# One full 128 by 128 score product per chunk in place of two partial ones, in a gated linear recurrence layer

**Trace summary.** The page is one execution under the profiler, slowest core; times in us unless marked ns, Lnnn a source line. Parts: engine busy times, 40 slices in busy tenths (PEclk is TensorE's granted clock), DMA queues, the critical chain, the costliest instruction groups (busy, mean ns, idle before and its releaser), DMA issues.

```text
span 1270.2 us, 29216 instructions; the slowest of 8 cores (1260.4 to 1270.2 us)
## 1 busy us (share of the span) xinstructions
PE 1170.9 (92%) x9320; PEld 654.7 (52%) x9320; DVE 833.7 (66%) x1488; ACT 732.8 (58%) x1235; POOL 668.0 (53%) x524
## 2 busy tenths in 40 slices
PE   0489999999999999999679999999999999979995
PEld 0246666666665666665535555544444444434442
DVE  0247777777777777777727666266776767775775
ACT  1476766777777677777424555366666666641222
POOL 2035767777766677777827667012222222124877
PEclk9999999999999999999879999999999999999998
DMA  9943444443330221231173653031311104020443
GB/s 162 268 89 46 68 68 68 68 68 60 47 52 14 35 35 35 35 52 35 35 166 95 195 159 108 10 68 35 67 35 34 35 2 83 2 84 30 154 166 117
DMA packets 21604, 94.66 MB, mean 75 GB/s; under 512 B 3280, under 2 KB 3536, under 8 KB 17744
## 3 DMA queue, kind: packets, MB, share of 16 engines
q0 software_dynamic: 10368, 55.71, 24.8%
q1 hardware_dynamic: 11088, 37.09, 8.7%
HBM read 123.33 MB, written 16.78 MB: 110 GB/s over the span
## 4 chain that ended last, share of the span: by engine, by line
PE 78%; DMA 9%; POOL 4%; DVE 3%; ACT 3%; issue 3%; DVEq 0%; ACTq 0%; SPq 0%; POOLq 0%
PE pair L728 11%; PE bank L755 9%; PE bank L796 8%; PE pair L532 8%; PE pair L543 8%; PE pair L558 8%; PE pair L521 8%; DMA sb_oT<-xT 3%; PE pair L813 3%; DMA sb_arena<-x 3%; PE pair L826 2%; PE bank L571 2%; DMA sb_oT<-ada_w 1%; POOL sb_arena L347 1%; DMA sb_arena<-hg_w_out 1%
## 5 line engine op out<-in xcount | busy, mean ns | idle before, releaser
L728 PE MATMUL pair<-sb_arena,sb_oT 128*128 128x512 bf16 x1024 | 230.6, 387 | 4.2 <-DMA sb_arena<-hg_w_out 4.2
L362 POOL TENSOR_TENSOR sb_arena<-sb_arena,sb_den 128x512 f32<-128x512 f32 x64 | 66.6, 1040 | 279.8 <-DVE sb_den L1349 279.8
L728 PEld LDWEIGHTS pair<-sb_arena,sb_oT 128*128 128x128 bf16 x1024 | 101.7, 99 | 127.1 <-issue 13.8
L1327 DVE TENSOR_TENSOR sb_arena<-sb_arena 128x1024 bf16<-128x1024 bf16 x124 | 92.6, 747 | 70.1 <-ACT sb_arena L1077 69.8
L1077 ACT ACTIVATE sb_arena<-pair 128x1024 bf16<-128x1024 f32 x124 | 126.6, 1021 | 20.6 <-PE pair L813 17.5
L347 POOL TENSOR_TENSOR sb_arena<-sb_arena 128x1024 f32<-128x1024 f32 x32 | 83.9, 2623 | 84.6 <-ACT sb_arena L1044 84.6
L521 PE MATMUL pair<-sb_hT,sb_arena 128*128 128x512 bf16 x512 | 123.2, 384 | 5.0 <-ACT sb_hT L897 4.8
L543 PE MATMUL pair<-sb_hT,sb_arena 128*128 128x512 bf16 x512 | 124.3, 387 | 3.1 <-DVE sb_arena L1169 3.1
L558 PE MATMUL pair<-sb_arena,sb_hT 128*128 128x128 bf16 x2048 | 124.8, 221 | 2.0 <-DMA sb_arena<-hg_w_qv 2.0
L532 PE MATMUL pair<-sb_hT,sb_arena 128*128 128x512 bf16 x512 | 123.6, 385 | 2.1 <-ACT sb_arena L907 2.1
L204 POOL TENSOR_TENSOR sb_arena<-sb_arena 128x512 f32<-128x512 f32 x64 | 67.2, 1050 | 107.9 <-DVE sb_arena L1178 103.1
(11 more groups left out here) (117 smaller groups left out, 2078.8 us busy)
## 6 DMA issues: line engine op xcount, KB each, us to landing
out<-sb_arena SPq DMA_DIRECT2D x32, 512.0 KB, 3.3
sb_oT<-ada_w POOLq DMA_DIRECT2D x12, 1024.0 KB, 15.0
sb_arena<-sw_w_in POOLq DMA_DIRECT2D x9, 1024.0 KB, 9.5
sb_arena<-hg_w_fz POOLq DMA_DIRECT2D x16, 512.0 KB, 8.8
sb_arena<-hg_w_qv POOLq DMA_DIRECT2D x16, 512.0 KB, 6.8
sb_arena<-x SPq DMA_DIRECT2D x16, 512.0 KB, 7.7
sb_arena<-out SPq DMA_DIRECT2D x16, 512.0 KB, 4.3
sb_oT<-xT POOLq DMA_DIRECT2D x3, 2048.0 KB, 42.8
```

Of the source, the lines that this page charges most:

```text
L728: mm = pe.matmul(banks[(tt % 2) * 2 + nb], oT[:, e, tt * 128:(tt + 1) * 128], w[:, nb * 512:(nb + 1) * 512], start=(e == 0), stop=(e == 15))
L1327: dve.tensor_tensor(p_, p_, Mk[o % 2][:, 1 - b, :, :].rearrange("p h t -> p (h t)"), ALU.mult).then_inc(pm1_ok, 1)
```

**Starting point.**

- time, median of 3 runs: 1267.4 us (1266.75 to 1268.82)
- span of the profiled execution, slowest core: 1270.2 us (other cores 1260.4 to 1268.1)
- mean granted TensorE clock, all cores: 0.978 to 0.984 of full speed
- TensorE busy with products: 1170.9 us (92% of the span), 9320 products
- weight loads: 654.7 us (52%)
- VectorE, ScalarE, GpSimd busy: 833.7, 732.8, 668.0 us

**Reference program.**

```python
def step(S, xs):
    q_, k_, v_, b_ = xs
    b_last = b_[..., -1, :]
    inter = jnp.einsum('bhtk,bhkv->bhtv', q_ * jnp.exp(b_), S)
    rel = jnp.where(causal, b_[..., :, None, :] - b_[..., None, :, :], -jnp.inf)
    decay = jnp.exp(rel)
    scores = jnp.einsum('bhtk,bhsk,bhtsk->bhts', q_, k_, decay)
    intra = jnp.einsum('bhts,bhsv->bhtv', scores, v_)
    k_dec = k_ * jnp.exp(b_last[..., None, :] - b_)
    S = S * jnp.exp(b_last)[..., None] + jnp.einsum('bhsk,bhsv->bhkv', k_dec, v_)
    return S, inter + intra
```

**Change tried.** For each chunk of a unit, the kernel before makes two products: all 128 keys against the last 64 queries, then the first 64 keys against the first 64 queries. The kernel after makes one product of all 128 keys against all 128 queries. The lower left quarter of each chunk's scores, which the mask doesn't read, is now written to PSUM and left there. The mask, the semaphores and the order of the groups stay as they were.

```diff
         def pe_Sc(U):
...
             if U > 0:
                 pe.wait_ge(pm_ok, U)
             for c in range(4):
-                c0 = c * 128
-                pe.matmul(banks[4][:, c0 + 64:c0 + 128], k_[:, c0:c0 + 128], q_[:, c0 + 64:c0 + 128], start=True, stop=True)
-            for c in range(4):
-                c0 = c * 128
-                mm = pe.matmul(banks[4][0:64, c0:c0 + 64], k_[:, c0:c0 + 64], q_[:, c0:c0 + 64], start=True, stop=True)
+                csl = slice(c * 128, (c + 1) * 128)
+                mm = pe.matmul(banks[4][:, csl], k_[:, csl], q_[:, csl], start=True, stop=True)
             mm.then_inc(sc_ps, 1)
```

**Predicted.** TensorE was taken to bound the recurrence layer. Saving 15.4 us on scores, less 1 us for four units at the last head and 2 us for groups reaching waits early, left about 12.4 us: 1255 us, range 1251 to 1261 us.

**Outcome.** New time over old: 0.9959, so close to no change.

The kernel after takes 1264.2 us (median of 5 runs, 1263.0 to 1265.5) against 1268.8 us (1266.8 to 1269.9) for the kernel before in the same comparison: a ratio of 0.9959, 95% interval 0.9948 to 0.997. That is faster by 0.4%, about 5 us, where 12.4 us were forecast; the time lies above the range.

A forecast was written before the change was run, and what follows sets the result against it.

The forecast's parts named there:

- the price of the scores: Scores of each unit: eight products of 64 columns take 0.46 us, four of 128 columns 0.22 us, saving about 0.24 us.
- the 15.4 us of the sum: Scores in the recurrence layer: about 0.24 us saved a unit over 64 units, before deductions for time off the path.
- the path: Recurrence layer: TensorE bounds it, others keep about a quarter slack, so its saving comes off the end, about 12.4 us.
- That term: Recurrence layer: an estimated 2 us lost in places where a group now reaches its wait earlier than its releaser.
- The rival of a slower end: Recurrence heads: new waits cost clock, adding 26 us over 15 heads, ending near 1279 us; chance of slower 0.04.

**Why the prediction was right in the price and wrong in what reaches the end.**

**The main cause.** Only about half of what the change takes out of TensorE's queue shortens the kernel, because twice in a head of four units TensorE waits for keys that GpSimd scales, and the scores of two of the four units are made while such a wait is coming. With the full product only in the second and third unit of each head the kernel took 0.9959 of the time before, the same ratio as with the whole change; with it only in the first and fourth, 0.9998. In the kernel after, the distance from the transposes of the second unit to those of the third fell from 9.12 to 8.89 us and that from the third to the fourth from 8.94 to 8.77 us; the other two stayed at 8.6 and 8.9 us. There the saving went into waiting. Without the two waits a head takes 34.96 us with partial products and 34.08 us with full ones, 0.88 us less; the waits, read from the starts, grew from 0.62 to 1.13 us a head and took 0.51 us of it back.

**What was right: the price of the scores.** The prediction read from the distances between starts that eight products of 64 columns take 0.46 us and four of 128 columns 0.22 us, so 0.24 us a unit. The new group takes 0.22 us. A product of 64 columns with weights of its own thus takes 0.057 us of TensorE's queue, as much as one of 128 columns (0.055 us): halving the columns had saved nothing. Where GpSimd was made to scale the keys ahead of an output and of the states, so that TensorE hardly waits for them, a head with full products takes 34.12 us against 34.98 us with partial ones: 0.86 us for four units, 0.215 us each. Over 64 units that is 13.8 us, near the 15.4 us of the sum. The recurrence stage of those two kernels differs by 14.3 us.

**What failed: the path.** The prediction reasoned that TensorE was busy for 198.66 of 200 us and the others for 140 to 150 us, that they therefore had a quarter in hand, and that what leaves TensorE's queue comes off the end except for about 3 us, of which an estimated 2 us were for groups that now reach a wait before its releaser. That term was too small: of the 14.3 us by which full products shorten the stage where TensorE hardly waits, 6.4 us were lost here. Busy time doesn't show the loop that runs through all four engines. The keys of a head's first unit depend on a projection, then on ScalarE, VectorE and GpSimd in turn, 10.9 us from TensorE and back in the head that the chain of waits was read from; those of the second unit depend on the first unit's transposes, then on VectorE and GpSimd, and came 8.9 us behind them. Each of the other engines is free for a quarter of the stretch, yet the chain as a whole was a little longer than the work that TensorE had beside it, in the kernel before already. What TensorE did beside this chain got shorter without effect; only what lies on TensorE's own part of the loop counted. Of four score groups two lie there, so the recurrence stage fell by 7.9 us (601.4 to 593.5 us) and not by 14.

**How the sign could have been seen.** The kernel before stood at the same place: the transposes started 0.49 us behind a product that takes 0.22 us, and changing GpSimd's order alone brought the partial products to 0.994 of the time before (34.98 us a head against 35.58). The busy share hid it, since the recorded end of a product lies about 0.16 us behind the point at which the next one could start. The Trainium skill, in "Perfetto Trace Analysis", section "Identifying the Most-Contended Engine", says that the matmul's busy share is not a good measure of how close TensorE is to its limit, because pipelined instructions look smaller in the trace, and names the achieved share of peak operations and the weight loads' busy share instead. The traces agree on the measure, though here the products look longer than what they take (0.38 against 0.22 us). The kernel with partial products and GpSimd's new order makes the same products and weight loads in each head as the kernel before, and its heads are 1.7% shorter. Between 200 and 400 us, on the slowest core of each, its weight loads are busy for 1.7% more (129.20 against 127.09 us), its products for only 0.7% more (200.00 against 198.66 us):

```profile
200.00:400.00 200.00, 200.00 (x1983) 129.20 (x1981) 146.61 (x281) 143.61 (x250) 139.72 (x129) 1.00 0.34 57
```

**The rival of a slower end did not come.** The prediction's strongest other outcome was that new waits cost clock. Between 100 and 580 us the listed waits of the kernel after are 0.3 to 0.7 us long, and the granted clock between 200 and 400 us is 1.00 in both kernels.

**From 7.9 us in the stage to about 5 us at the end.** What follows the recurrence stage takes 617.0 us in the mean of the cores before and after, but 612 to 623 us from core to core, and the slowest core counts. In the profiled execution after, core 0 waits 3.55 us for the output weights and its granted clock from 640 to 660 us is 0.70; core 1 doesn't wait and has 0.95:

```profile
640.00:660.00 20.00, 15.84 (x50) 5.97 (x51) 4.56 (x6) 2.22 (x4) 2.85 (x3) 0.70 0.64 161
```
```profile
640.00:660.00 20.00, 20.00 (x90) 8.78 (x88) 9.71 (x15) 2.46 (x6) 6.35 (x3) 0.95 0.46 108
```

The kernel before has cores of both kinds too, its slowest with a wait of 4.2 us. In the profiled pair the slowest core is 6.8 us shorter (1270.2 to 1263.4 us). The choice of the slowest core is not the whole of it: over all runs the mean of the cores, too, fell by only 4.9 us (1261.6 us in 13 runs of the kernel before, 1256.7 us in 5 of the kernel after), and by 4.4 us with full products in the second and third unit of each head alone, where the stage took 593.6 us. Part may lie in the one profiled execution of the kernel before, whose cores took 1264.6 us in the mean, longer than in any of those 13 runs (1259.8 to 1262.5 us). What the remaining 2 to 3 us are was not separated, and stays open.

**What to carry to other kernels.**

Before an engine's saving is counted, find the places where that engine waits once in each period, however little, and follow each wait back round the loop to where the chain left this engine: only the work between the end of a wait and that point is on the path, and work between that point and the next wait is free already. On TensorE read waits as the distance between starts less what the same group takes elsewhere, not as idle time in the rows. Where the chain runs through an engine with a lower busy share, moving two operations in that engine's order can be worth as much as the shorter products: here 0.994 against 0.9959, with intervals that overlap, and 10.4 against 7.9 us in the recurrence stage. Both together gave 0.986 and 24.7 us in the stage, more than the sum of the two.

**What the runs showed of the hardware that was not expected.**

GpSimd's and VectorE's operations got longer where they ran side by side. In the kernel after, the running sum (L1175) starts while GpSimd scales an output and overlaps the scaling of keys (L212) by 1.12 us; they take 2.02 and 2.18 us. In the kernel with full products and GpSimd's new order they overlap by 0.54 us and took 1.22 and 1.59 us. First the kernel after, then the other:

```profile
321.22 2.02 DVE L1175 TENSOR_TENSOR_SCAN sb_arena<-sb_smask,sb_arena 128x512 f32<-128x512 f32 x1
...
322.12 2.18 POOL L212 TENSOR_TENSOR sb_arena<-sb_arena 128x512 bf16<-128x512 f32 x1
```
```profile
311.36 1.05 POOL L204 TENSOR_TENSOR sb_arena<-sb_arena 128x512 f32<-128x512 f32 x1 [3.88 <-DVE sb_arena L1175]
...
312.70 1.22 DVE L1175 TENSOR_TENSOR_SCAN sb_arena<-sb_smask,sb_arena 128x512 f32<-128x512 f32 x1
...
313.38 1.59 POOL L212 TENSOR_TENSOR sb_arena<-sb_arena 128x512 bf16<-128x512 f32 x1 [0.98 <-ACT sb_arena L937]
315.24 1.05 POOL L222 TENSOR_TENSOR sb_arena<-sb_arena 128x512 bf16<-128x512 bf16 x1 [0.27 <-POOL sb_arena L212]
```

On the whole of core 0 of the kernel after, the 27 scalings of keys that touch no running sum took 1.26 to 1.30 us, and the 29 that share 0.7 us or more with one took 2.11 to 2.20 us. No run changed the overlap alone.

So the new order shortened GpSimd's leg in two ways. At this place the time from the start of GpSimd's first operation for the unit (L204) to the start of the last scaling of the keys (L222) fell from 4.69 us (319.87 to 324.56 us) to 3.88 us: 0.23 us by the earlier start of the scaling between them, the rest by its shorter time. How much each gave over all heads was not measured apart.
